# The second column half of the first pair of row tiles by seven block products, in the output stages and the embedding gate

### Which function is being tuned?

```python
def _even_layer(...):
    ...
    y = jnp.concatenate([ya..., yb...], axis=-1) * jax.nn.silu(g)
    x = x + gate * (y @ w_out)                # output stage "gated", 10 row tiles with the context
    ...
        xc = xc + gate_c * (yc @ w_out)

def _odd_layer(...):
    ...
    x = x + gate * (y @ w_out)                # output stage "final", 8 row tiles, then rmsnorm

def second_block(...):
        ...
        h = h + jnp.concatenate([attn, ssm], axis=-1) @ w_out[i]            # output stage "plain"
        gate = jax.nn.sigmoid(rms_norm(h, ple_norm[i]) @ w_ple_gate[i])     # embedding gate, "ple"
        h = h + gate * (p[i] @ w_ple_proj[i])
```

### Which lines change?

In the first pair of row tiles, the second half of the columns also goes by seven block products; the first half stays as it was. So the row sums of the first pair are made too, and all four sums of the second half's weights come after the first tile's output and ahead of the second's. The sums of the first half's weights move between the block results of the new half (two at each of the first two spots), and the row sums of the second pair to its third spot. The transpositions that stood between the ordinary products of the second half move to the first two spots of the block products.

```diff
-                 "slabs": [new_slab(n, p) for n, p in zip(ws, pieces)]}
+                 "slabs": [new_slab(ws[c], pieces[c]) for c in (1, 0)][::-1]}
...
-                if p:
-                    at = (tiles[2 * p], tiles[2 * p + 1]) if yT is not None else (product_turned(2 * p), product_turned(2 * p + 1))
-                    pair["rows"] = new_rows(yT, *at, sums_at(p))
+                at = (tiles[2 * p], tiles[2 * p + 1]) if yT is not None else (product_turned(2 * p), product_turned(2 * p + 1))
+                pair["rows"] = new_rows(yT, *at, sums_at(p))
...
-                    if p == 0:
+                    if p == 0 and c == 0:
                         for i, j in enumerate(pair["tiles"]):
                             j["m"][c] = weights[ws[c]]["last"] = main.new("dve")
                             if kind == "plain":
                                 r["embedded"][i, c] = turn.new("act")
-                                if c == 0:
-                                    turn_later(2 + i)
+                                turn_later(2 + i)
                     else:
                         pair["quads"][c] = new_quad(r["slabs"][c], pair["rows"])
                         for spot in range(3):
+                            if kind == "plain" and p == 0 and spot < 2:
+                                r["embedded"][spot, c] = turn.new("act")
                             if (p, c, spot) in r["later"]:
                                 turn_later(r["later"][p, c, spot])
                             number_turns(r["jobs"].get((p, c, spot), []))
...
-                v = hT3[:, :, S:S + L] if p == 1 else y[:, :, 256 * (p - 2):256 * (p - 1)]
+                v = hT3[:, :, S:S + L] if p == 1 else y[:, :, 256 * (p - 2):256 * (p - 1)] if p else hT3[:, :, 512:768]
...
-            ple["slabs"].append(new_slab(n, [RQ[:, c:c + 1024] for c in ((7168, 8192, 9216), (13312, 14336, 15360))[j]]))
+        ple["slabs"] = [new_slab(ple["w"][j], [RQ[:, c:c + 1024] for c in ((7168, 8192, 9216), (13312, 14336, 15360))[j]])
...
-            if p:
-                pair["rows"] = new_rows(hT3, 2 * p, 2 * p + 1, last_sums_at(p))
+            pair["rows"] = new_rows(hT3, 2 * p, 2 * p + 1, last_sums_at(p))
...
-                if p == 0:
+                if p == 0 and c == 0:
                     for i, j in enumerate(pair["tiles"]):
...
                     pair["quads"][c] = new_quad(ple["slabs"][c], pair["rows"])
+                    for i, j in enumerate(pair["tiles"]) if p == 0 else ():
+                        j["jobs"][c] = turns_ple.get((i, c), [])
+                        number_turns(j["jobs"][c])
...
+                            wait_weights(pe, st["w"][c])
+                            if pair["at"] or c:
 
                                 def turn_some(spot):
+                                    if not pair["at"] and (spot, c) in st["embedded"]:
+                                        turn_embedding(spot, c, st["embedded"][spot, c])
                                     if (pair["at"], c, spot) in st["later"]:
                                         turn_product(ts[st["later"][pair["at"], c, spot]])
                                     turn_groups(st["jobs"].get((pair["at"], c, spot), []))
...
                                 if (i, c) in st["embedded"]:
                                     turn_embedding(i, c, st["embedded"][i, c])
-                                    if c == 0:
-                                        turn_product(ts[2 + i])
+                                    turn_product(ts[2 + i])
...
+                            wait_weights(pe, st["w"][c])
+                            if pair["at"] or c:
+
+                                def turn_some(spot):
+                                    if not pair["at"] and spot < 2:
+                                        turn_groups(pair["tiles"][spot]["jobs"][c])
+
+                                seven_products(pair["quads"][c], turn_some)
                                 for j in pair["tiles"][::-1]:
                                     embedding_product(j, c)
                                 continue
-                            wait_weights(pe, st["w"][c])
...
-                    if plain and p == 1:
-                        for i in range(3):
-                            dve.wait_ge(s_gstore[i], 16 * len(range(i, 16, 3)))
                     for c in range(2):
-                        if p == 0:
+                        if plain and p == 0 and c == 1:
+                            for i in range(3):
+                                dve.wait_ge(s_gstore[i], 16 * len(range(i, 16, 3)))
+                        if p == 0 and c == 0:
                             for i, j in enumerate(pair["tiles"]):
                                 f = j["m"][c]
                                 main.wait_full(dve, f)
                                 fence()
                                 drained(main, dve.tensor_copy(temp, main.bank(f)), f)
                                 added(j, c, temp)
-                                if plain and c == 0:
+                                if plain:
                                     product_out(ts_[2 + i])
                                     if i == 0:
                                         product(ts_[3])
                                 if i == 0:
-                                    for n in range(3):
-                                        combined_weights(st["slabs"][c], n)
-                                    if c == 0 and not plain:
-                                        combined_rows(pairs[1]["rows"])
-                                else:
-                                    combined_weights(st["slabs"][c], 3)
-                                    if c == 0 and plain:
-                                        rows_combined(pairs[1])
+                                    rows_combined(pair)
+                                    for n in range(4):
+                                        combined_weights(st["slabs"][1], n)
...
                             def between(spot):
-                                if plain and spot == 0 and p < 3 and (p, c) != (2, 1):
+                                if p == 0 and spot < 2:
+                                    for n in (2 * spot, 2 * spot + 1):
+                                        combined_weights(st["slabs"][0], n)
+                                if p == 0 and spot == 2:
+                                    rows_combined(pairs[1])
+                                if plain and spot == 0 and 0 < p < 3 and (p, c) != (2, 1):
                                     product(ts_[2 + 2 * p + c])
                                 if spot == 0 and c == 0:
...
-                                if spot == (2 if plain else 0) and c == 1 and p + 1 < len(pairs):
+                                if spot == (2 if plain else 0) and c == 1 and 0 < p and p + 1 < len(pairs):
                                     rows_combined(pairs[p + 1])
...
-                            if p == 0:
+                            if p == 0 and c == 0:
                                 for i, j in enumerate(pair["tiles"]):
                                     main.wait_drained(dve, j["fg"][c])
                                     embedded(j, c, RS[:, 512 * (2 * c + i):512 * (2 * c + i) + 512])
                                     normed_groups(j["jobs"][c])
                                     if i == 0:
-                                        for n in range(3):
-                                            combined_weights(st["slabs"][c], n)
-                                        if c == 0:
-                                            combined_rows(pairs[1]["rows"])
-                                    else:
-                                        combined_weights(st["slabs"][c], 3)
+                                        combined_rows(pair["rows"])
+                                        for n in range(4):
+                                            combined_weights(st["slabs"][1], n)
                                 continue
                             so_a, so_b = [RS[:, 1024 * c + 512 * i:1024 * c + 512 * i + 512] for i in range(2)]
 
                             def between(spot):
-                                if spot == 0 and c == 1 and p + 1 < len(pairs):
+                                if p == 0 and spot < 2:
+                                    for n in (2 * spot, 2 * spot + 1):
+                                        combined_weights(st["slabs"][0], n)
+                                    normed_groups(pair["tiles"][spot]["jobs"][c])
+                                if spot == (0 if p else 2) and c == 1 and p + 1 < len(pairs):
                                     combined_rows(pairs[p + 1]["rows"])
...
-                        for c in range(2):
-                            for i in range(2):
-                                f = st["embedded"][i, c]
-                                turn.wait_full(act, f)
```

(36 more changed lines are left out.)

### What did one profiled run look like?

One profiled execution on the slowest core, in us unless ns is written; L12 is line 12 of the kernel. 1 busy time (PEld: TensorE's weight loads), 2 busy tenths in 40 slices (PEclk: granted clock), 3 DMA queues, 4 the chain that ended last, 5 costly groups with the idle time before them and its releaser, 6 DMA issues.

```text
span 2621.0 us, 37526 instructions
## 1 busy us (share of the span) xinstructions
PE 2561.3 (98%) x14026; PEld 1876.9 (72%) x14026; DVE 1524.4 (58%) x3904; ACT 800.9 (31%) x1756; POOL 223.3 (9%) x401
## 2 busy tenths in 40 slices
PE   6999999999999999999999999999999999999999
PEld 3477688777778685466688777868678776545867
DVE  2357677599866664344453476657768574515554
ACT  2236511176721123322210066113212264121211
POOL 0100000000011000000042021200000002012000
PEclk9999999999999999999999999999999999999999
DMA  7121000022013130211001010622240104316321
GB/s 261 27 104 49 22 33 33 33 73 76 14 49 112 65 105 32 101 41 41 9 25 39 33 48 29 98 80 90 103 145 33 69 18 111 109 62 243 102 107 56
DMA packets 73059, 188.77 MB, mean 72 GB/s; under 512 B 6989, under 2 KB 9745, under 8 KB 71953
## 3 DMA queue, kind: packets, MB, share of 16 engines
q0 software_dynamic: 26656, 94.84, 11.4%
q1 hardware_dynamic: 45472, 91.16, 9.9%
q10 hardware_dynamic: 752, 0.38, 0.0%
HBM read 143.69 MB, written 43.01 MB: 71 GB/s over the span
## 4 chain that ended last, share of the span: by engine, by line
PE 93%; DVE 3%; ACT 2%; issue 1%; DMA 0%; ACTq 0%; DVEq 0%
PE psum L1391 36%; PE psum L1723 12%; PE psum L1663 8%; PE psum L1736 7%; PE psum L1754 5%; PE psum L1751 4%; PE psum L1832 4%; PE psum L1605 3%; PE psum L1505 3%; PE psum L1377 2%; PE psum L1358 1%; PE psum L1904 1%; PE psum L1922 1%; PE psum L1891 1%; PE psum L1638 1%
## 5 line engine op out<-in xcount | busy, mean ns | idle before, releaser
L3206 ACT ACTIVATE RP<-RP,small 128x1280 f32<-128x1280 f32 (+11 forms) x274 | 252.7, 923 | 199.1 <-DVE small L2751 199.0
L1723 PE MATMUL psum<-RQ 64*128 64x256 f32 (+5 forms) x1344 | 296.0, 498 | 2.0 <-DVE small L2751 1.2
L2751 DVE CUSTOM_DVE_ANT_0 RP<-psum,small 128x512 f32<-128x512 f32 (+1 forms) x382 | 201.8, 574 | 110.1 <-PE psum L1736 86.5
L1663 PE MATMUL psum<-RW,hT 128*128 128x512 f32 (+2 forms) x640 | 237.8, 527 | 1.0 <-ACT hT L2956 1.0
L1723 PEld LDWEIGHTS psum<-RQ 64*128 64x128 f32 (+1 forms) x1344 | 145.6, 188 | 88.7 <-issue 57.4
L1736 PE MATMUL psum<-ident,RP 128*128 128x128 f32 x1388 | 192.3, 280 | 8.7 <-DVE RP L2765 3.6
L1663 PEld LDWEIGHTS psum<-RW,hT 128*128 128x128 f32 x640 | 135.2, 215 | 87.5 <-issue 69.8
L1391 PE MATMUL psum<-RW,hT 128*128 128x256 f32 x864 | 196.0, 379 | 0.0
L3219 ACT ACTIVATE RP<-psum 128x512 f32<-128x512 f32 (+1 forms) x304 | 154.0, 525 | 136.5 <-PE psum L1736 125.9
L1736 PEld LDWEIGHTS psum<-ident,RP 128*128 128x128 f32 x1388 | 151.4, 141 | 61.0 <-issue 52.5
L1391 PEld LDWEIGHTS psum<-RW,hT 128*128 128x128 f32 x864 | 163.8, 190 | 25.0 <-issue 2.4
(11 more groups left out here) (485 smaller groups left out, 3941.7 us busy)
## 6 DMA issues: line engine op xcount, KB each, us to landing
RW<-in_w_in SPq DMA_DIRECT2D x7, 2048.0 KB, 7.8
RW<-in_od_w_ada SPq DMA_DIRECT2D x6, 2048.0 KB, 8.0
RW<-in_ev_w_in SPq DMA_DIRECT2D x5, 2048.0 KB, 7.7
RW<-in_od_w_in SPq DMA_DIRECT2D x5, 2048.0 KB, 7.9
RQ<-in_ev_w_ada SPq DMA_DIRECT2D x4, 2048.0 KB, 19.4
RX<-in_x POOLq DMA_DIRECT2D x12, 512.0 KB, 7.3
y_even<-YR POOLq DMA_DIRECT2D x20, 256.0 KB, 2.3
RP<-y_even POOLq DMA_DIRECT2D x20, 256.0 KB, 3.7
```

The source lines that it names most:

```text
L1663: last = pe.matmul(main.bank(f)[:, 0:nc_], lhs_of(st["lhs"], j["t"], kk), w, start=kk == 0, stop=kk == kn - 1)
L1723: last = pe.matmul(main.bank(f)[:, 0:pc["w"]], q, kk[:, keys], start=i == 0, stop=i == len(u["qk"]) - 1)
L2751: drained(main, dve.tensor_tensor_reduce(pair_slot(st, u, lane)[:, pc["at"]:pc["at"] + pc["w"]], main.bank(f)[:, 0:pc["w"]], add, -scale, ...
L3206: fn(pr, pr, ACT.Exp, bias=mins[:, at, lane, n - 1:n], scale=-1.0, accum_out=sums[:, at, lane:lane + 1]).then_inc(s_pexp, 1)
```

### How long did it take before?

| | before |
|---|---|
| time, median of 3 runs | 2624.97 us (2623.61 to 2625.51) |
| span of the profiled execution | 2621.0 us |
| granted TensorE clock, mean | 0.994 |
| TensorE matmul busy | 2561.3 us, 98% |
| VectorE busy | 1524.4 us, 58% |
| ScalarE busy | 800.9 us, 31% |
| chain that ended last | TensorE 93%, VectorE 3%, ScalarE 2% |
| ordinary products of the output stages (L1605) in that chain | 3% |
| block products (L1391) in that chain | 36% |

### What did the forecast say?

TensorE was taken to bound the kernel wherever the change acts, so time is what it issues plus new waits. The terms -0.3 - 0.8 + 3.1 + 0.8 = +2.8 us on 2625.0 gave 2627.7 us, range 2622.5 to 2632.

### Faster or slower?

Change in run time: +0.32%.

| | before | after |
|---|---|---|
| time, median (runs) | 2624.28 us (8; 2623.03 to 2625.51) | 2631.89 us (8; 2626.95 to 2633.76) |
| ratio after to before | | 1.0032, 95% interval 1.0022 to 1.0041 |
| span of the profiled execution | 2621.0 us | 2631.7 us (its own time: 2633.55 us) |
| granted TensorE clock, mean | 0.994 | 0.992 |

The kernel became slower by 0.32%, 8.4 us by the ratio. So of the 10.7 us that the span gained, 10.3 are idle time of TensorE (59.7 us before, 70.0 after).

The account below looks back on a forecast made before the run.

Parts of the forecast that it names:

- The saving of seven block products for eight: In each of four stages, seven block products (12.09 us) replace ordinary products (13.74 us): 1.65 us less, 6.6 us in all.
- The first two output stages: Gated and final output stages: VectorE's sums fit almost exactly, waits of 1.4 and 0.8 us, leaving gains of 0.3 and 0.8 us.
- The plain stage: Last output stage: 7.8 us of sums delay the copy of turned tile 3, TensorE waits about 5 us, net 3.1 us slower.
- The embedding gate: In the embedding gate, turn copies move behind the sums; two waits near 2 us each cost 0.8 us net after the credit.
- The way to the other side: VectorE's late work absorbed, DMA waits shrinking, bank free earlier: whole credit stays, 2618.5 us; chance of over 0.2% faster 0.08.

### Why was the prediction wrong?

The kernel was predicted 2.7 us slower, most likely unchanged within 0.2%; it is 8.4 us slower by the ratio, 1.0032 (1.0022 to 1.0041), three times as much, and its 2631.89 us lie only just inside the range, which ended at 2632. The main cause is of the kind that was forecast: the change gives VectorE more sums to make, and they stand ahead of the copies that free the two transposition banks, so that TensorE waits. In the plain output stage it waits 4.3 us, and in the embedding gate 3.4 us, behind the 7.8 us of sums for the new block products; in the gate it waits another 2.0 us behind two sums of the first half's weights, which the change moved. With the same operations in another order, the 7.8 us of sums where VectorE had nothing to do but wait for a load, the waits of 4.3 and 3.4 us went, and the kernel took 2619.85 us, ratio 0.9983 (0.9973 to 0.9993) to the one before. The direction and the main mechanism were right; the step that failed is the sizing of the embedding gate, and next to it the low clock behind the waits, which the sum put at nothing.

- **The saving of seven block products for eight, 1.65 us for each stage: right.** With the sums earlier the plain stage is 1.64 us shorter than before.
- **The first two output stages, gains of 0.3 and 0.8 us: right in kind.** The traces give 0.45 and 1.24 us. Of the 1.4 us of waiting forecast in the gated stage 1.2 came, of the 0.8 us in the final stage 0.4. With the change in these two alone the kernel took 2623.18 us, ratio 0.9994 (0.9984 to 1.0003).
- **The plain stage, 3.1 us slower: too small, 4.5 us measured.** The wait was put at 5 us and was 4.27. What was missing is what TensorE does behind it: the granted clock was 0.50, and block products that take 3.8 us at full clock took 5.5. With products of no use filling that wait, the clock stayed at 1.00 and the stage was 1.8 us shorter, though the bank came free only 0.1 us sooner.
- **The embedding gate, 0.8 us slower: the step that failed most, 5.6 us measured.** The forecast's own numbers do not add up: two waits near 2 us, less 1.65 us saved, are 2.4 us; where the other 1.6 went it does not say. (In the plain stage, 5 less 1.65 is 3.4, given as 3.1. With both put right the sum is 4.6 us and not 2.8.) To this come 1.4 us on the first wait (3.40 and not 2; the x_mix load landed 14.1 us after the stage's first product, against 12.9 before, and the sums began only then) and about 1.6 us of low clock after it (transpositions 1.97 us for 1.04, products 2.52 for 1.89). The second wait, 1.97 us, was sized rightly. With the gate's part of the change undone and the rest kept, the kernel took 2623.56 us, ratio 1.0003 (0.9994 to 1.0012), and the gate was as long as before.
- **The way to the other side, VectorE's late work absorbed as the waits for DMA shrink: came in small part.** VectorE's wait for the load shrank from 5.55 us to 4.62 in the plain stage, and grew from 7.11 to 8.29 in the gate. In the changed order both loads stand on the chain that ended last, right ahead of the sums, so a later load there makes the wait longer. They do not force the waits: work placed in the idle time before they landed was free.

The Trainium skill, page "TensorE: Matmul & The Clock Gate", Part 1 (The HAM clock gate), says that the array's clock has two rates, set by how busy the engine has been recently. The traces agree: 1.00 up to the wait of 4.27 us, 0.50 behind it, and 1.00 throughout where the wait was filled.

Still open: that filling the wait is what kept the clock at 1.00 rests on one profiled execution, the fastest of its kernel, which also lacks low clocks that the other five traces have in a stretch the edit does not touch. For it speaks that behind the same wait of some 4 us the clock was low in both traces that have it unfilled, and 1.00 in the three where that wait is absent. Why the x_mix load landed later, and what that cost, was not isolated by a run of its own; with VectorE's old order in the gate a load 1.0 us late cost nothing. The times of the kernel with the gate undone (1.0003) and of the whole change (1.0032) lie 7.6 us apart where the traces give the gate 5.6; both fit the intervals. Nor was a kernel run in which the two sums of the first half's weights come after the turn copy, which should take away the wait of 2.0 us that stayed.

### What carries over to other kernels?

Before moving work onto a helping engine ahead of a full main engine, list what that engine releases (banks, buffers) behind the new work, and put the new work where the helper idles on a transfer; here the same operations made the kernel 0.32% slower in one order and 0.17% faster than before in another. Do this for every place the new work goes: reordering one group of sums left the 2.0 us wait behind the other. Price a new wait of several microseconds on TensorE at its length plus what runs at the lower clock after it, 1.6 to 1.7 us in this kernel. And check each net figure of a forecast against its own terms: two waits of 2 us less 1.65 are not 0.8.

### What did the runs show of the hardware?

The clock behind a wait of 1.97 us stayed at 1.00 (products of 1.89 us follow it, in three traces), while behind waits of 3.40, 3.99 and 4.27 us it was at the lower level.

The same instructions with the same idle time before them do not always meet the same clock. At the start of the final stage TensorE has the same short waits in every kernel (0.30, 1.19 and 0.83 us), and the kernel before ran on at 1.00, the changed one at about half speed for some 3 us (stretches of before, then after; at 1740 us before still has 1.00):

```profile
1738.00:1740.00 2.00, 0.85 (x5) 1.00 0.99 377
```

```profile
1738.00:1740.00 2.00, 1.47 (x2) 0.54 1.04 408
1740.00:1742.00 2.00, 2.00 (x4) 0.60 1.02 387
```

The kernel with the gate undone, which has the same final stage as the changed one, shows 1.00 there; the three other kernels with that final stage show 0.50 to 0.64. Such a stretch costs 1.5 us (67.69 us for the final stage against 66.17), and the changed kernel's runs spread over 6.8 us; so one profiled span may mislead by several microseconds about a change of this size, and lengths of stages between like instructions, with the clock beside them, are the safer reading.
